# Depthwise convolution as products over two token phases, with ScalarE evictions and two on-chip transfers per chunk

**Profiler page.** One profiled execution on the slowest core, in us unless ns is written; L12 is line 12 of the kernel. 1 busy time (PEld: TensorE's weight loads), 2 busy tenths in 40 slices (PEclk: granted clock), 3 DMA queues, 4 the chain that ended last, 5 costly groups with the idle time before them and its releaser, 6 DMA issues.

```text
span 1640.4 us, 27612 instructions; the slowest of 8 cores (1627.1 to 1640.4 us)
## 1 busy us (share of the span) xinstructions
PE 1583.5 (97%) x9068; PEld 751.2 (46%) x9068; DVE 795.1 (48%) x1319; ACT 543.5 (33%) x1255; POOL 481.5 (29%) x541
## 2 busy tenths in 40 slices
PE   4999999999999999899999999999999999999997
PEld 1555455544444444344444444444444444444455
DVE  2322233665683467675445676633657772213222
ACT  3311122423452324353433344413233452222112
POOL 0011023233352353535131243513315631302002
PEclk9999999999999999999999999999999999999998
DMA  8999879899669679897844773656679875435646
GB/s 197 201 211 180 142 125 179 173 223 240 186 153 228 200 170 235 178 197 136 270 163 142 203 203 101 188 166 164 174 221 244 181 244 181 146 118 188 191 139 221
DMA packets 114602, 303.50 MB, mean 185 GB/s; under 512 B 14176, under 2 KB 37984, under 8 KB 114272
## 3 DMA queue, kind: packets, MB, share of 16 engines
q1 hardware_dynamic: 94496, 234.41, 46.1%
q0 software_dynamic: 19248, 66.23, 26.9%
q10 hardware_dynamic: 720, 1.09, 0.2%
HBM read 307.02 MB, written 67.17 MB: 228 GB/s over the span
## 4 chain that ended last, share of the span: by engine, by line
PE 81%; DMA 7%; DVE 5%; issue 3%; ACT 2%; POOL 1%; SPq 1%; DVEq 0%; ACTq 0%; POOLq 0%
PE ps L595 55%; PE ps L630 14%; PE ps L716 3%; PE ps L657 2%; PE psb L595 2%; DMA wac<-ws 2%; DMA ush<-uT 2%; PE psb L680 1%; DMA RR<-ush 1%; DMA S<-xT 1%; DVE xnF L907 1%; PE ps L640 1%; DVE cq L1039 1%; PE ps L693 1%; SPq L1195 1%
## 5 line engine op out<-in xcount | busy, mean ns | idle before, releaser
L595 PE MATMUL ps<-xnF,ws 128*128 128x512 bf16 x2464 | 547.8, 380 | 5.1 <-DVE xnF L907 3.9
L595 PEld LDWEIGHTS ps<-xnF,ws 128*128 128x128 bf16 x2464 | 239.4, 98 | 301.4 <-issue 20.9
L595 PE MATMUL ps<-xnM,ws 128*128 128x512 bf16 x1536 | 345.3, 380 | 0.1
L630 PE MATMUL ps<-Hb,ws 128*128 128x512 bf16 (+2 forms) x1408 | 272.3, 354 | 3.1 <-DMA ws<-wdc 2.5
L786 ACT ACTIVATE tm<-ps 128x512 f32<-128x512 f32 (+1 forms) x198 | 110.1, 559 | 421.0 <-PE ps L595 418.5
L595 PEld LDWEIGHTS ps<-xnM,ws 128*128 128x128 bf16 x1536 | 149.1, 98 | 180.5 <-issue 5.7
L630 PEld LDWEIGHTS ps<-Hb,ws 128*128 128x128 bf16 x1408 | 130.8, 99 | 139.7 <-issue 6.5
L921 DVE TENSOR_TENSOR Hb<-tm,ps 128x512 bf16<-128x512 f32 x96 | 65.7, 686 | 203.5 <-PE ps L595 186.3
L1081 POOL TENSOR_TENSOR acc<-acc,tm 128x512 f32<-128x512 f32 (+2 forms) x63 | 74.9, 1189 | 304.1 <-ACT tm L742 298.4
L595 PE MATMUL ps<-cq,ws 128*128 128x512 bf16 (+2 forms) x992 | 141.5, 296 | 1.8 <-DVE tm L886 1.0
L742 ACT ACTIVATE tm<-X 128x512 f32<-128x512 f32 (+2 forms) x91 | 54.0, 596 | 209.5 <-DVE X L933 175.6
(11 more groups left out here) (152 smaller groups left out, 1568.1 us busy)
## 6 DMA issues: line engine op xcount, KB each, us to landing
ws<-wac SPq DMA_DIRECT2D x225, 512.0 KB, 4.7
ws<-wall POOLq DMA_DIRECT2D x77, 512.0 KB, 8.9
wac<-ws SPq DMA_DIRECT2D x70, 512.0 KB, 9.0
ws<-wdc SPq DMA_DIRECT2D x80, 352.0 KB, 3.5
RR<-ush SPq DMA_DIRECT2D x128, 135.0 KB, 6.7
ws<-wd POOLq DMA_DIRECT2D x48, 352.0 KB, 7.8
wdc<-ws SPq DMA_DIRECT2D x32, 352.0 KB, 7.5
X<-xT SPq DMA_DIRECT2D x28, 256.0 KB, 9.2
```

Source lines behind the costliest of these rows:

```text
L595: m = mul(p[:, 0:N], lhsT=w[:, c, sub * 128:sub * 128 + 128], rhs=rhs[:, c, 0:N], start=c == 0, stop=c == 7)
L630: m = mul(p[:, 0:N], lhsT=w[:, j, :], rhs=h[:, fc, lo:hi], start=fc == 0, stop=fc == NFC - 1)
```

**Timings so far.**

- time, median of 3 runs (lowest to highest): 1643.17 us (1641.86 to 1644.18)
- the profiled execution: time, span of its slowest core: 1641.49 us, 1640.4 us
- spans of the 8 cores: 1627.1 to 1640.4 us
- TensorE products, busy: 1583.5 us (97%), 9068 products
- VectorE, ScalarE, GpSimd, busy: 795.1, 543.5, 481.5 us
- moved by DMA: 303.50 MB in 114602 packets

**Computes.**

```python
def causal_depthwise_conv(u, w, b):
    # u (B, S, C), w (CONV_WIDTH, C): out[t] = sum_k w[k] * u[t - (K-1) + k]
    out = lax.conv_general_dilated(u, w[:, None, :], window_strides=(1,),
        padding=((CONV_WIDTH - 1, 0),), dimension_numbers=("NWC", "WIO", "NWC"),
        feature_group_count=u.shape[-1])
    return out + b

def conformer_conv_branch(glu_a, glu_b, dw_w, dw_b, ln_g, ln_b, w_proj):
    u = glu_a * jax.nn.sigmoid(glu_b)
    u = causal_depthwise_conv(u, dw_w, dw_b)          # width 31, 1024 channels
    u = jax.nn.silu(layernorm(u, ln_g, ln_b))         # norm over channels
    return u @ w_proj
# ...
merged = (jax.nn.sigmoid(g_conv + gb_conv) * conv_out
          + jax.nn.sigmoid(g_attn + gb_attn) * attn_out)
```

**Change tried.** Tokens are split by parity. `ush` and RR hold even and odd tokens in separate rows; RR has four copies, shifted by one pair of tokens each, of 16 channels by 2 parities. A product contracts 4 pairs of taps by 16 channels into 16 channels by 2 output parities, over 256 pairs of tokens. A chunk takes 4 steps for each of 8 channel groups, again 32 products. Channels of the groups 0 to 3 and 4 to 7 stand in the two halves of a bank. ScalarE evicts both halves into a temporary tile, with a bias each, and two transfers sort it into `cvo`, where a row now holds its even tokens and then its odd ones; the squares are a step of their own (`csq`) behind the transfers (`cin`). The product of the gates reads the convolution's side by parity. ORDER is merged anew with the new steps.

```diff
-RW = 28 + NT
+HT = NT // 2
+RW = HT + 12
...
-            for n in range(8 + LAG):
-                self.put("C", *[("uin", t, n - 1)][:1 <= n < 9], *[("conv", t, n - LAG)][:n >= LAG])
+            for n in range(8 + LAG + 2):
+                self.put("C", *[("uin", t, n - 1)][:1 <= n < 9], *[("conv", t, n - LAG)][:LAG <= n < 8 + LAG])
+                self.put("C", *[("cin", t, n - LAG - 1)][:LAG < n < 9 + LAG], *[("csq", t, n - LAG - 2)][:n >= LAG + 2])
...
     if kind == "conv":
+        return [(("ev",) + st[1:], ("csq",) + st[1:])]
+    if kind == "csq":
         return [(("sq",) + st, st)] if st[2] else []
...
-    ush_d = dt("ush", [8, 128, TL], BF16, kind="Internal").ap()
+    ush_d = dt("ush", [8, 128, 2, TL // 2], BF16, kind="Internal").ap()
...
-        RR = sb("RR", [128, NRR, 4, RW], BF16)
+        RR = sb("RR", [128, NRR, 8, RW], BF16)
...
                     pe.wait_ge(rl[cc % NRR], rl[cc % NRR].of(t, cc, 3))
-                    for j in range(8):
-                        for g in range(4):
-                            m = mul(p[32 * g:32 * g + 32, :], lhsT=w[:, cc % 2, g, 32 * j:32 * j + 32], rhs=RR[:, cc % NRR, g, 4 * j:4 * j + NT],
-                                    start=j == 0, stop=j == 7)
+                    for r in range(2):
+                        for j in range(4):
+                            for q in range(4):
+                                m = mul(p[32 * q:32 * q + 32, HT * r:HT * r + HT], lhsT=w[:, cc % 2, r, j, q, :],
+                                        rhs=RR[:, cc % NRR, 4 * r + q, 4 * j:4 * j + HT], start=j == 0, stop=j == 3)
...
                 elif kind == "conv":
                     t, cc = st[1:]
-                    act.wait_ge(cv, cv.of(t, cc))
-                    out = lnB[:] if cc == 0 else fill_tile("sq", "conv", t, cc)
+                    act.wait_ge(mm, mm.of("cv", t, cc))
+                    out = fill_tile("ev", t, cc)
+                    f_(out=out[:, 0:HT], in_=bank("cv", t, cc)[:, 0:HT], func=AF.Identity, scale=0.5, bias=cols[:, C_DWB, cc:cc + 1])
+                    f_(out=out[:, HT:NT], in_=bank("cv", t, cc)[:, HT:NT], func=AF.Identity, scale=0.5,
+                       bias=cols[:, C_DWB2, cc:cc + 1]).then_inc(cv.h, cv.mark(t, cc))
+                elif kind == "csq":
+                    t, cc = st[1:]
+                    act.wait_ge(*moved(t, cc))
+                    out = lnB[:] if cc == 0 else fill_tile("sq", "csq", t, cc)
...
-                    stt(out=out, in0=tile("glu", t, cc)[:, 0:N], scalar=1.0, in1=bank("ga", t, cc)[:, 0:N], op0=ALU.add, op1=ALU.mult).then_inc(uk.h, uk.mark(t, cc))
-                elif kind == "conv":
-                    t, cc = st[1:]
-                    dve.wait_ge(mm, mm.of("cv", t, cc))
-                    tsc(out=cvo[:, cc, :], in0=bank("cv", t, cc)[:, :], scalar1=0.5, scalar2=cols[:, C_DWB, cc:cc + 1], op0=ALU.mult,
-                        op1=ALU.add).then_inc(cv.h, cv.mark(t, cc))
+                    stt(out=in_parts(out), in0=by_parity(tile("glu", t, cc)[:, 0:N]), scalar=1.0, in1=by_parity(bank("ga", t, cc)[:, 0:N]), op0=ALU.add, op1=ALU.mult).then_inc(uk.h, uk.mark(t, cc))
...
-                        z = tile(y, t, dc)
-                        stt(out=z, in0=z, scalar=1.0, in1=bank(p, t, dc)[:, :], op0=ALU.add, op1=ALU.mult).then_inc(gp_.h, gp_.mark(p, t, dc))
+                        z, b = tile(y, t, dc), bank(p, t, dc)[:, :]
+                        if p == "ppc":
+                            z, b = by_parity(z), in_parts(b)
+                        stt(out=z, in0=z, scalar=1.0, in1=b, op0=ALU.add, op1=ALU.mult).then_inc(gp_.h, gp_.mark(p, t, dc))
...
-                    b0 = HALO + t * NT - 31
+                    b0 = (HALO + t * NT) // 2 - 15
                     for k in range(4):
                         dma(out=RR[32 * k:32 * k + 32, cc % NRR, :, :],
-                            in_=ush_d[cc][:, b0 + k:b0 + k + RW].rearrange("(g c) t -> c g t", g=4)).then_inc(y.h, y.mark(t, cc, k))
+                            in_=ush_d[cc][:, :, b0 + k:b0 + k + RW].rearrange("(g c) x m -> (c x) g m", g=8)).then_inc(y.h, y.mark(t, cc, k))
+                elif kind == "cin":
+                    t, cc = st[1:]
+                    y = cl[cc % 4]
+                    sp.wait_ge(cv, cv.of(t, cc))
+                    for r in range(2):
+                        dma(out=cvo[64 * r:64 * r + 64, cc, :], in_=tile("ev", t, cc)[:, HT * r:HT * r + HT]).then_inc(y.h, y.mark(t, cc, r))
```

More of the change, by code:

```diff
@@ L27 @@
 MAIN, EVERY = (0, 1, 2, 3), (4, 5, 0, 1, 2, 3)
-C_FFN1, C_MIX, C_FFN2, C_FIN, C_DWB, C_LNG, C_LNB, C_GBC, C_GBA = range(9)
+NCOL = 10
+C_FFN1, C_MIX, C_FFN2, C_FIN, C_DWB, C_LNG, C_LNB, C_GBC, C_GBA, C_DWB2 = range(NCOL)
 FFNS = [(0, 0), (0, 1), (0, 2), (1, 0), (0, 3), (1, 1), (1, 2), (1, 3), (1, 4)]
@@ L113 @@
 ORDER = """
[L114 to L119, removed]
+2XNX5N2FNF5NF2HNH3NHF2NH2G2H2GH2GXF2H4FH2FGF2GF4G2FH3G3H2XH2G2H4F2HT2G2FH2G2H2FHG4TG4TN3T2HT2F5TG2FNG2THGF2NG2
+HG2NFHG2MF3MF4M2F7MF6MFMFMAF3MFAFA2MCM2CMAFMCAM3C2M2C2AMCMCMACA6C2FAFAF5CAFA2CFXCA4CF2C2F3C2F2CA2C2FAM2A3CMCAF
+CA6MT4M2TMTM5T10MF3MPM3PTM3FMF5MF2MF3MF2MACMACMCMA2F4CA2CAMCAMAM2A3C2FCA3CA7CFCA3CF2C2FCFCAF3CA2FAXC2FACFA4FA5
+C2FCFCAFAFM2FMFMOM4OTXT2M2T2M2TNT3M4N2TN5MFMT7M2FM3F5M2F8MF2M2FMAMA2CFA2MACMA4CFA3CM2CAM2CAMFA4CFA2FA6CFCAX5CF
+CFCFAFCACPCFCFAC2FAPCFP3CPCA2FCF2M2A2FACFMF2M3TF3MT4M3TMTMT2MTF8MF4M2FMFMFMF9M2FMCA2FAMAFCMF2CMAMCA3CMACACM2CA
+2CACFCFMFA3CFCACP5CFA2CFA2CAP2CFCPF2CACFCP2C2FAC4FA2CM2FA3OFAMC2OACF14M2F7MFM2FM12FP3FPF2P3F2O8F2O16FO7FO2F2O2
+FO2F6O
 """
@@ L337, in build_nc @@
     w2_d = dt("w2", [4, 128, 2048], F32, kind="ExternalInput").ap()
-    cols_d = dt("cols", [128, 9, 8], F32, kind="ExternalInput").ap()
+    cols_d = dt("cols", [128, NCOL, 8], F32, kind="ExternalInput").ap()
     misc_d = dt("misc", [128, 32], F32, kind="ExternalInput").ap()
@@ L394, in build_nc @@
         onesf = sb("onesf_sb", [128, 128], F32)
-        cols = sb("cols_sb", [128, 9, 8], F32)
-        hcols = sb("hcols_sb", [128, 9, 8], F32)
+        cols = sb("cols_sb", [128, NCOL, 8], F32)
+        hcols = sb("hcols_sb", [128, NCOL, 8], F32)
         misc = sb("misc_sb", [128, 32], F32)
@@ L440, in block @@
             if key[0] == "W":
-                return s.rearrange("p (x g c) -> p x g c", x=2, g=4)
+                return s.rearrange("p (x r j q c) -> p x r j q c", x=2, r=2, j=4, q=4)
             return s.rearrange("p (k c) -> p k c", k=8)
@@ L476, in build_nc @@
         cv = sem("cv")
+        cl = sems("cl", 4)
         csq = sem("csq")
@@ L530, in tile_free @@
             k, r = name[0], name[1:]
+            if k == "ev":
+                return moved(*r)
             if k == "gu":
@@ L535, in tile_free @@
             if k == "sq":
-                return (ca, ca.of("q", *r[1:])) if r[0] == "conv" else (ak, ak.of(*r))
+                return (ca, ca.of("q", *r[1:])) if r[0] == "csq" else (ak, ak.of(*r))
             if k in ("r1", "r2") and r[0] == "k":
@@ L547, in tile_free, with moved, by_parity, in_parts @@
             return mg, mg.of(*r)
+        def moved(t, cc):
+            return cl[cc % 4], cl[cc % 4].of(t, cc, 1)
+        def by_parity(a):
+            return a.rearrange("p (m x) -> p x m", x=2)
+        def in_parts(a):
+            return a.rearrange("p (x m) -> p x m", x=2)
         def landed(n):
@@ L1096, in pool_program @@
                     tt(out=qa[:, qc, :], in0=tile("r1", "q", t, qc), in1=tile("r2", "q", t, qc), op=ALU.add).then_inc(rk.h, rk.mark("q", t, qc))
-                elif kind == "conv":
+                elif kind == "csq":
                     t, cc = st[1:]
                     if cc:
-                        pool.wait_ge(cv, cv.of(t, cc))
+                        pool.wait_ge(*moved(t, cc))
                         if cc == 1:
+                            pool.wait_ge(*moved(t, 0))
                             if t == 0:
@@ L1108, in pool_program @@
                         pool.wait_ge(csq, csq.of(t, cc))
-                        tt(out=lnB[:], in0=lnB[:], in1=tile("sq", "conv", t, cc), op=ALU.add).then_inc(ca.h, ca.mark("q", t, cc))
+                        tt(out=lnB[:], in0=lnB[:], in1=tile("sq", "csq", t, cc), op=ALU.add).then_inc(ca.h, ca.mark("q", t, cc))
                 elif kind == "at":
@@ L1180, in sp_program @@
                     N, b0 = hi - lo, lo if t == H else HALO + t * NT
-                    dma(out=ush_d[cc][:, b0:b0 + N], in_=uT[:, u % NU, 0:N]).then_inc(ul[u % NU].h, ul[u % NU].mark(u))
+                    dma(out=ush_d[cc][:, :, b0 // 2:(b0 + N) // 2], in_=uT[:, u % NU, 0:N].rearrange("p (x m) -> p x m", x=2)).then_inc(ul[u % NU].h, ul[u % NU].mark(u))
                 elif kind == "uin":
@@ L1274, in _pack_shared @@
     gate_b = np.asarray(inp["gate_b"][0], f)
-    vecs = [inp["ffn1_norm"][0], inp["mix_norm"][0], inp["ffn2_norm"][0], inp["final_norm"], inp["conv_dw_b"][0],
-            inp["conv_ln_g"][0], inp["conv_ln_b"][0], gate_b[:1024], gate_b[1024:]]
```

(12 more changed lines are left out.)

**Estimate beforehand.** The prediction took TensorE, busy 1583.5 of 1640.4 us, to bound the kernel. From 1643 us it took 27 us for halved products and gave back 5 us for moves and order: 1621 us, range 1607 to 1640.

**Effect.** The edit cost 1.0% of the run time.

The changed kernel took 1658.78 us (median of 4 runs, 1654.59 to 1661.26) against 1642.51 us before: a ratio of 1.0104, with a 95% interval of 1.0078 to 1.013. That is slower by 16 us, clear of the noise, where 1621 us had been forecast. On the chips of the experiments further on, pairs of cores were slowed in many executions: the times and traces given there are of executions or cores that were not slowed, and a median span is the median of all such cores of a kernel, from all its executions.

What follows compares the result with a forecast made beforehand.

Steps and rivals of the forecast that it cites:

- The size of the saving: Convolution's 1024 products, 256 columns for 512: from 63.8 us to 31.9 or 36.8 us, saving 26 to 32, taken as 27.
- time taken off TensorE there should reach the end: In the convolution's stretches: TensorE, busy 1583.5 of 1640.4 us, sets the end, so the 27 us saved shorten the kernel.
- I give back 5 us for that and for the new order: Whole kernel: 5 us lost to scarce queue slack in the first convolution, where RR's transfers are waited for, and to reordering.
- The transfers were seen as a step between eviction and squares: Convolution: 64 on-chip transfers (8.4 MB) come between eviction and squares, for which ScalarE and GpSimd already waited 96.0 and 71.4 us.
- VectorE's relief of 24 us: Convolution's evictions: VectorE loses 32 of 742 ns each, 24 us, which ScalarE takes over in two halves each.
- ScalarE did have room: Convolution's evictions: ScalarE, at 33% busy, has room for the 32 evictions taken over from VectorE.
- The strongest way to the other side: Each of four tiles: smaller pieces and added transfers make weights and RR late, TensorE waits 8 us more, giving 1648 us.
- the place without slack: First convolution: the queues, slack in most slices, have none here; transfers for RR, landing in 6.7 us, are already waited for.
- The direction: Whole kernel: that the change makes it slower, given a chance of 0.09, against 0.86 for faster and 0.05 for same.

Runs made afterwards that it cites:

- whole rows: The changed kernel with u written and read back in whole rows as before, parity sorting of RR left out: 1648.02, 1650.70 and 1650.89 us.

**Why the prediction was wrong.**

The main cause: the 27 us that the change takes off TensorE did not reach the end. With the products alone halved to 256 columns, half of the taps left out and nothing else changed, the kernel took 1638.29 us against 1638.2 us before, as TensorE then waited for what the other engines and the transfers deliver. So nothing paid for the rest of the change, which took 15 us more. Each row of the table adds to the one above it (us; on the second chip the kernel before took 1638.47 and 1646.17 us, with a median span of 1633.5 us):

| the kernel before, with | time | median span of its cores |
|---|---|---|
| nothing changed | 1638.2 | 1632.5 |
| halved products | 1638.29 | 1629.8 |
| the new order too (on the second chip) | 1642.08 | 1635.2 |
| ScalarE's evictions, parity and smaller pieces too | 1645.78 | 1636.6 |
| the sorting transfers too: all of the change (on the second chip) | 1653.29 | 1645.7 |

The second, the fourth and the last time are of one execution each, so a step of 4 us is uncertain (three executions of the halved products in the new order lie 3.7 us apart); the largest step by both columns is that of the transfers, with 7.5 and 9.1 us.

- The size of the saving was right. At 36 ns for each of 1024 products, what products of 32 columns with their own weight loads took, the convolution was put at 36.8 us, and it took 36.6 us, 27 us less than the 63.8 us before. By the Trainium skill, "TensorEngine Tiling (Array Packing)", section "Key Properties", different tiles of the array can load weights and multiply in parallel. The trace agrees for the products, with 36.6 us for 1024 of them whose mean passage is 292 ns.
- The step that failed is "time taken off TensorE there should reach the end". It was read from 97% busy, 81% of the chain and only 5.3 us of waiting ahead of those products. With halved products alone none of the 27 us reached the time of the slowest core, and 2.7 us reached the median span. The wait for Pr, the probabilities of attention that GpSimd hands out, rose from 6.0 to 15.5 us in the mean of the cores. It is read from these waits, and not shown by itself, that the other engines' chain was only a little shorter than TensorE's work there; the share of the busiest engine does not tell. The waits of 7.5 us for Pr and 3.8 us for PT (its transpose) in the kernel before could have been read as a sign.
- "I give back 5 us for that and for the new order" was mis-sized: after the halved products, the rest of the change took 15 us. The order was not looked at as a change of its own, though the diff replaces all of it. With the old work, the new order alone took 1654.63 us, 16.4 us more than before; with halved products it took 3.8 us more. The two effects do not add up, so 16.4 us is not its share in the changed kernel.
- Two collisions are seen with the new order, and neither has a price. GpSimd's sums for the layer norm now run while VectorE scales the maxima of attention: with the old work in the new order that 128x4 operation went from 172 to 440 ns in the mean and from 11.0 to 28.2 us in all, and ScalarE's wait for it from 10.5 to 45.1 us. The Trainium skill, "SBUF — State Buffer", section "Who interferes with whom", says that VectorE and GpSimd share one pair of ports as an exclusive lock, which VectorE's tensor_scalar may need. The timeline agrees in so far as the small operation ends with GpSimd's sums, after 1.77, 3.18 and 2.56 us; it outlasts the first of two sums. But with halved products the operation is just as long (28.4 us) where the order costs only 3.8 us. In the other collision a weight load on GpSimd waits 10.8 us for a slot to be stored, ahead of the product that attention needs next, which leaves TensorE idle for 7.5 us. Four of eight cores have it in that kernel, and the slowest has not. No run took either away by itself.
- The transfers were seen as a step between eviction and squares, and put with the order at 5 us; by themselves they took 7.5 us. They land in a median of 7.5 us, with DMA engines that are 91 to 99% full in three of the four stretches. In the order before, they cost 44 us (1658 to 1703 us), with TensorE waiting 28.1 us for the layer norm's sums; the new order makes room for them. Issued from ScalarE's queue they landed in 6.6 to 7.2 us by core and gained nothing.
- VectorE's relief of 24 us was hardly one: its busy time went from 795.1 to 792.5 us, as the small scaling alone took 15.8 us more. ScalarE did have room, with 25 us more of work.
- The strongest way to the other side was put at late weights and late RR, 8 us more in each tile, 1648 us. The wait for RR did grow, from 5.3 to 17.0 us on the slowest cores, but in the main not for the reason given: with the new order and halved products, without small pieces or transfers, it was 12.8 us in the mean of the cores and 18.4 us at the most, and whole rows gained 2.6 us. Waits for weights came to 8.2 us on the slowest core, from 3.1 us. The first convolution was named as the place without slack, but in the kernel before the DMA share was 0.81 there and 0.96 in the second, which had 4.7 of the 5.3 us. The direction was one of the ways foreseen, at 9%, and by another mechanism.

Open is why the new order costs 16.4 us with the old products and 3.8 us with halved ones, what each collision costs, and what the best order for the new work would be.

**What to carry to other kernels.**

Where several engines take turns in a fixed order, the share of the busiest says little about what a cut in its work is worth; make that cut alone, leaving out work if need be, before building what it takes to have it for real. A new order of the same steps is a change in itself and is worth a run by itself, with the old work and with the new: here it cost 16.4 us with the one and 3.8 us with half of the columns. Where a small operation of VectorE stands on a chain that others wait for, look at what GpSimd does at that moment.

**What the runs showed of the hardware.**

An operation of VectorE on 128x4 elements, 0.17 us alone, took up to 3.18 us while GpSimd worked through sums of 128x512. A transfer of 128 KB within on-chip memory took 2.7 us at the least and 14.2 us at the most from issue to landing, 6.9 to 7.5 us in the median by core from SyncE's queue and 6.6 to 7.2 us from ScalarE's. Products of 256 columns on four column groups took 36 ns each against 62 ns for 512 columns.
